# Packing the scores of a diagonal pair of key tiles into one run of PSUM columns

## The diff under test

In a diagonal pair, the scores of the second tile leave out the 128 queries that can't reach it, and start at column 0 of the second bank. So the scores of the pair are one run of columns, 0 to 896 or 256 to 640 of the two banks, and the exponential reads and writes that run as one access instead of two. The triangle's matmul, the value matmuls and GpSimd's mask follow the new places. One small product on VectorE, four columns times a factor per partition, becomes a product with the factor broadcast.

```diff
                         for e in range(2):
                             kt = 2 * kp + e
-                            m = pe.matmul(bank(b + e, lo), lhsT=KT[:, head, 128 * kt:128 * kt + 128], rhs=QZ[c][:, head, lo:512],
+                            if e == 0 or i < 0:
+                                out, first = bank(b + e, lo), lo
+                            else:
+                                out, first = bank(b + 1, 0, 384 - lo), lo + 128
+                            m = pe.matmul(out, lhsT=KT[:, head, 128 * kt:128 * kt + 128], rhs=QZ[c][:, head, first:512],
                                           start=True, stop=i < 0 or mask_after(t))
                         if i >= 0 and not mask_after(t):
-                            for e in range(2):
-                                m = pe.matmul(bank(b + e, lo + 128 * e, lo + 128 * e + 128), lhsT=ident, rhs=negmask, start=False, stop=True)
+                            for out in (bank(b, lo, lo + 128), bank(b + 1, 0, 128)):
+                                m = pe.matmul(out, lhsT=ident, rhs=negmask, start=False, stop=True)
...
+                            early = 128 * (kt - 4 * t) if e and i >= 0 else 0
                             for q in range(max(0, kt - 4 * t), 4):
+                                at = 512 * e + 128 * q - early
                                 m = pe.matmul(bank(bo + q // 2, 129 * (q % 2), 129 * (q % 2) + 129),
-                                              lhsT=PT[v % 3][:, 512 * e + 128 * q:512 * e + 128 * q + 128], rhs=Vb[:, kt, head, 0:129],
+                                              lhsT=PT[v % 3][:, at:at + 128], rhs=Vb[:, kt, head, 0:129],
...
-                        src = PS[:, 1024 * (U % 2):1024 * (U % 2) + 1024].rearrange("p (e q) -> p e q", e=2)[:, :, lo:512]
-                        dst = PT[v % 3].rearrange("p (e q) -> p e q", e=2)[:, :, lo:512]
-                        act.activation(out=dst, in_=src, func=AF.Exp, bias=kq2[:, 16 + p // 2:17 + p // 2], scale=SM_SCALE).then_inc(
+                        hi = 896 - lo if i >= 0 else 1024
+                        act.activation(out=PT[v % 3][:, lo:hi], in_=PS[:, 1024 * (U % 2) + lo:1024 * (U % 2) + hi], func=AF.Exp, bias=kq2[:, 16 + p // 2:17 + p // 2], scale=SM_SCALE).then_inc(
...
-                        dve.tensor_scalar_mul(out=rs2, in0=rs1, scalar1=neglam).then_inc(rvec.sem, rvec.one(T, p, 1))
+                        dve.tensor_tensor(out=rs2, in0=rs1, in1=neglam.broadcast_to([128, 4]), op=ALU.mult).then_inc(rvec.sem, rvec.one(T, p, 1))
...
-                        both = PT[v % 3][:, lo:lo + 512 + 256].rearrange("p (a b) -> p a b", b=128)[:, 0:6:5, :]
+                        both = PT[v % 3][:, lo:lo + 1024 - 2 * lo].rearrange("p (a b) -> p a b", a=2)[:, :, 0:128]
```

## What the kernel has to compute

```python
D_MODEL, BATCH, SEQ, HEAD_DIM, N_HEADS, V_DIM = 1024, 16, 2048, 64, 8, 128
def block(args):                       # 128 queries at a time
    qi, i = args
    s = jnp.einsum('bqchd,bkchd->bchqk', qi, k).astype(jnp.float32) * sm_scale
    qpos = i * Q_BLOCK + jnp.arange(Q_BLOCK)
    mask = kpos[None, :] <= qpos[:, None]
    s = jnp.where(mask, s, jnp.finfo(jnp.float32).min)
    p = jax.nn.softmax(s, axis=-1)
    attn = p[:, 0] - lam_full * p[:, 1]
    return jnp.einsum('bhqk,bkhe->bqhe', attn.astype(v.dtype), v)
```

## Baseline

| | |
|---|---|
| time, median of 3 runs | 3290.56 us (3286.41 to 3291.81) |
| profiled execution: its time, span of its slowest core | 3287.94 us, 3286.4 us |
| busy: PE, DVE, ACT, POOL | 93%, 60%, 51%, 34% |
| chain that ended last: PE, ACT, DVE, issue | 65%, 15%, 9%, 6% |
| score matmuls (L605) | x1280, 355.6 us busy |
| exponentials (L875) | x640, 613.2 us busy |
| value matmuls (L630) | x4352, 354.3 us busy |
| mask products (L1483) | x128, 83.0 us busy |

### One profiled run, no edit

The page is one execution under the profiler, slowest core; times in us unless marked ns, Lnnn a source line. Parts: engine busy times, 40 slices in busy tenths (PEclk is TensorE's granted clock), DMA queues, the critical chain, the costliest instruction groups (busy, mean ns, idle before and its releaser), DMA issues.

```text
span 3286.4 us, 51672 instructions; the slowest of 8 cores (3279.3 to 3286.4 us)
## 1 busy us (share of the span) xinstructions
PE 3041.7 (93%) x17728; PEld 1539.9 (47%) x17728; DVE 1981.6 (60%) x2773; ACT 1669.1 (51%) x2141; POOL 1111.3 (34%) x1113
## 2 busy tenths in 40 slices
PE   3999999898989899999999999997898989999997
PEld 0444444555555554444444444444555555444443
DVE  6686783566343356559857858637463524672971
ACT  2462341438585864446346324325658588452642
POOL 4363241312222324236526624312213232340631
PEclk9999999989999999999999999998999999999998
DMA  6343453461506024456447434452350510553634
GB/s 146 58 82 57 69 95 60 78 101 18 90 7 98 2 49 83 82 99 138 74 77 158 74 69 77 85 93 50 65 92 13 85 20 14 84 88 60 126 62 96
DMA packets 72747, 244.17 MB, mean 74 GB/s; under 512 B 8080, under 2 KB 8720, under 8 KB 72496
## 3 DMA queue, kind: packets, MB, share of 16 engines
q0 software_dynamic: 53776, 206.95, 38.1%
q1 hardware_dynamic: 17568, 31.81, 3.3%
q10 hardware_dynamic: 1152, 2.10, 0.2%
HBM read 430.85 MB, written 16.78 MB: 136 GB/s over the span
## 4 chain that ended last, share of the span: by engine, by line
PE 65%; ACT 15%; DVE 9%; issue 6%; POOL 2%; DMA 1%; ACTq 0%; SPq 0%; DVEq 0%; POOLq 0%
PE PS L423 30%; PE PS L468 17%; ACT arena L875 14%; DVE arena L933 6%; PE PS L545 6%; PE PS L398 3%; PE PS L573 3%; PE PS L605 2%; PE PS L343 1%; DVE H L933 1%; PE PS L530 1%; DVE xTs L933 1%; POOL arena L1373 1%; ACT arena L767 1%; PE PS L630 0%
## 5 line engine op out<-in xcount | busy, mean ns | idle before, releaser
L423 PE MATMUL PS<-H,ring 128*128 128x512 bf16 x5632 | 1228.8, 380 | 29.1 <-DVE arena L933 21.9
L933 DVE SCALAR_TENSOR_TENSOR arena<-PS,vecs,arena 128x1023 f32<-128x1023 f32 x704 | 891.0, 1278 | 205.8 <-ACT uh L770 126.9
L423 PEld LDWEIGHTS PS<-H,ring 128*128 128x128 bf16 x5632 | 549.9, 98 | 699.3 <-issue 45.6
L767 ACT ACTIVATE arena<-PS,vecs 128x1024 f32<-128x1024 f32 x352 | 423.7, 1204 | 530.4 <-PE PS L423 529.2
L875 ACT ACTIVATE arena<-PS,kq 128x1024 bf16<-128x1024 f32 (+1 forms) x640 | 613.2, 1027 | 57.8 <-PE PS L605 31.6
L468 PE MATMUL PS<-arena 128*128 128x512 bf16 x2816 | 623.4, 380 | 7.6 <-DMA arena<-wdn 3.4
L1425 POOL TENSOR_TENSOR arena<-arena 128x1024 bf16<-128x1024 f32 x176 | 416.3, 2365 | 590.0 <-ACT arena L753 589.5
L468 PEld LDWEIGHTS PS<-arena 128*128 128x128 bf16 x2816 | 275.6, 98 | 342.4 <-issue 13.1
L605 PE MATMUL PS<-arena 128*128 128x512 bf16 (+1 forms) x1280 | 355.6, 360 | 75.2 <-ACT arena L875 73.1
L630 PE MATMUL PS<-arena 128*128 128x129 bf16 x4352 | 354.3, 221 | 30.3 <-POOL arena L1483 17.4
L630 PEld LDWEIGHTS PS<-arena 128*128 128x128 bf16 x4352 | 290.6, 98 | 151.3 <-issue 61.9
(11 more groups left out here) (111 smaller groups left out, 2352.8 us busy)
## 6 DMA issues: line engine op xcount, KB each, us to landing
ring<-wup POOLq DMA_DIRECT2D x176, 512.0 KB, 5.5
arena<-wdn POOLq DMA_DIRECT2D x64, 704.0 KB, 7.2
xTs<-xT SPq DMA_DIRECT2D x64, 256.0 KB, 8.6
ring<-wk POOLq DMA_DIRECT2D x32, 512.0 KB, 6.2
ring<-wq POOLq DMA_DIRECT2D x32, 512.0 KB, 7.7
ring<-wv POOLq DMA_DIRECT2D x32, 512.0 KB, 5.7
ring<-wo POOLq DMA_DIRECT2D x32, 512.0 KB, 5.5
outT<-xTs SPq DMA_DIRECT2D x56, 256.0 KB, 4.5
```

What stands on the lines that cost most here:

```text
L423: m = pe.matmul(bank(2 * p + half), lhsT=w[:, kc, 128 * part:128 * part + 128], rhs=H[half][:, kc, :], start=kc == 0, stop=kc == 7)
L767: act.activation(out=y, in_=PS[:, 1024 * p:1024 * p + 1024], func=AF.Identity, bias=vcol(C_CB + l * 44 + ch), scale=vcol(C_CW + (l * 3 + 2 ...
L933: return dve.scalar_tensor_tensor(out=out, in0=in0, scalar=scalar, in1=in1, op0=op0, op1=op1)
```

## On the chip

New time over old: 0.9949, so faster.

The changed kernel takes 3272.62 us, median of 6 runs, against 3290.61 us: the ratio is 0.9949, 95% interval [0.9935, 0.9962], so 12.5 to 21.4 us less. The forecast was 3278.5 us (3268 to 3287). The profiled execution took 3272.36 us; core 6, whose rows are shown before, has a span of 3270.6 us, 15.8 less than before. Runs in which the cores of one die ran at a lower clock are left out of the ratios and of the experiments' times, which leaves a single time for two of these; without them the two medians here are 3271.98 and 3290.56 us.

A forecast was written before the change was run, and what follows sets the result against it. ScalarE was taken to set the pace past t = 0, VectorE at t = 0. 10.3 us from long exponentials at t = 1 to 3 plus 2 us at t = 0, about 12 us, gave 3278.5 us, range 3268 to 3287.

The forecast's parts named there:

- The direction: Whole kernel: faster by over 0.2% given 0.78, within 0.2% 0.18, slower 0.04.
- That half of the removed columns, the short exponential's, would not count: End of each pass: the next scores wait for the long exponential's banks, so shortening the short one only lengthens ScalarE's idle time.
- 10.3 us for the long exponential at t = 1 to 3 (96 passes at 0.107 us): Attention stages past t = 0: 128 fewer columns in each pass's long diagonal exponential count fully, 10.3 us.
- GpSimd's mask: Masking of diagonal pairs: its new stride was claimed to be worth nothing on the path.
- That the narrower score matmul is worth nothing on the path outside t = 0: Second tile's score matmul in diagonal pairs: its 128 fewer columns were put at nothing on the path.
- That VectorE hides most of the gain at t = 0, leaving 2 us: t = 0 stages: VectorE, busy 36.19 of 45.00 us, hides most of the 32 passes' possible gain; 2 us remain.
- The estimate of 0.16 us a pass: t = 0 stages: each of 32 passes could gain about 0.16 us, before what VectorE hides.
- this multiply, which the prediction had put at nothing: VectorE's small product with the factor broadcast: claimed to be worth nothing on the path.
- the way to the other side: Projections behind t = 0: TensorE's granted clock falls longer, eating the 12 us and a little more, 3293 us; slower given 0.04.

## Review

### Why the prediction was right, and where its sum was short

The direction and the mechanism held, and the time came out inside the range. The main cause: a pass through the key tiles ends in a long and a short diagonal exponential, and the long one, 896 columns where it read 1024, takes 1005 ns where it took 1112. In the stages t = 1 to 3 the exponential behind it starts as soon as ScalarE is free, so all of that comes out of the pass: 96 passes at 0.107 us are 10.3 of the 16.2 us by which the attention stages became shorter. With the long one packed alone the kernel took 3273.04 us against 3272.36 in the profiled execution with both, and the passes were as short; with the short one packed alone it took 3285.77 against 3286.99 us before, ratio 0.9996 [0.9985, 1.0007], and the passes at t = 1 to 3 stayed as they were.

**That half of the removed columns, the short exponential's, would not count: right.** The next pass's first scores must wait until the long exponential has released its two banks, the two score matmuls take 0.59 us, and at t = 1 the next exponential starts 0.99 to 1.00 us after the short one's start, whether that is 0.68 or 0.57 us long. Shortening it moved ScalarE's idle time from 0.31 to 0.42 us a pass, in the profile's total from 31.6 to 40 us, and the length of the pass not at all. So 27 us of ScalarE's work became a gain of 16, and some of that came from elsewhere.

**10.3 us for the long exponential at t = 1 to 3 (96 passes at 0.107 us): right for that term.** At t = 2 and 3 the passes fell by 0.105 us and the four stages by 7.3 us together; 64 times 0.107 is 6.8. GpSimd's mask, which acts there and got a new stride, was put at nothing, and its products took as long as before (82.7 us busy, 83.0 before).

**That the narrower score matmul is worth nothing on the path outside t = 0: wrong at t = 1.** There a pass fell by 0.160, not 0.107 us. The long exponential waits for its own scores and the masks' matmuls: it started 1.10 us after the exponential before it, against 1.01 where nothing holds one up. The 128 columns that the second score matmul lost brought this to 1.05. With the scores alone computed at the old width it was 1.11 again, and the pass 4.01 instead of 3.96 us. In 32 passes that is 1.7 us. The profile's idle column does not show this wait: consecutive exponentials overlap by 0.10 us, and a wait shorter than that lies under the end of the previous instruction.

**That VectorE hides most of the gain at t = 0, leaving 2 us: wrong in size.** The estimate of 0.16 us a pass was right (2.115 to 1.955 us; 2.008 with the old score width). But VectorE's busy share, 36.19 of 45.00 us, was read as if it held up nearly every pass, and it holds up a part of them. Passes 1 to 6 of the 16 gave 0.9 us in either sequence, as ScalarE's and TensorE's alternation sets five of them. Passes 10 to 13 gave nothing by the packing: three of them became shorter by 0.16 us each, and the next, the longest of the stage, went from 9.05 to 9.38 us on core 6. All four took 15.37 us before, 15.23 after, and as much with either exponential packed alone; with VectorE's multiply put back in the changed kernel they took 15.37. So VectorE sets them, and the 0.14 us are its shorter multiply's. 32 passes at 0.16 would be 5.1 us; 3.8 came out, some 0.4 of it by this multiply, which the prediction had put at nothing.

Together: 3.8 at t = 0, 5.1 at t = 1 and 7.3 at t = 2 and 3 are 16.2 us, where the prediction had 2, 3.4 and 6.9. As the way to the other side the prediction named the clock: the lighter t = 0 stage would let TensorE's granted clock stay low for longer, into the projections behind it, and that would eat the whole gain. Something of the kind came, at a tenth of that size. The stretch behind the t = 0 stage became 0.55 us longer in each sequence, 1.1 us in all (means of the cores). In sequence one the mean clock of the 18 us behind the stage was 0.91 on every core before; after, the four cores at 0.81 took 67.96 us for the stretch and the four at 0.99 or 1.00 took 67.12 to 67.15. That the lighter stage caused this was not tested by itself.

### What to carry to other kernels

Columns taken from an engine that sets the pace count only where the next instruction waits for that engine; behind a short instruction that already ends early they only lengthen a wait. To find such places, read the starts of consecutive instructions and compare the steps, not the busy times and the idle column: an engine whose instructions overlap can wait for another one without a line that says so. And a busy share over a stage doesn't tell how many of its passes an engine holds up; list the passes before pricing a gain away, and look for a lower clock behind the stage as well as in it.

### What the runs showed of the hardware

The exponential's length goes by its columns, and two runs of columns cost no more than one. Medians at t = 0 are 1114, 1007 and 573 ns for 1024, 896 and 384 columns in one run; a line through the longest and the shortest gives 681 ns at 512 columns, and 512 columns in two runs took 680. From 1024 to 896 and from 512 to 384, 128 columns cost 107 ns, which is 0.836 ns a column. The Trainium skill (ScalarE: Activation LUTs, What ACT_TABLE_LOAD costs) gives 280 ns and 0.833 ns a column for an activation whose bias is one value per partition: estimated by it, 384 columns would be 600 ns and 896 be 1026, and the trace is about 20 to 30 ns lower with nearly the same slope. The page also lets consecutive activations overlap by about 93 ns; here the trace has them 1.11 us long and 1.01 apart.

The same four columns times a factor per partition took VectorE a median of 230 ns with the factor as a scalar operand and 163 with the factor broadcast as a second tensor. With the scalar operand put back the passes at t = 1 took the same 3.957 us; passes 10 to 13 at t = 0, with two such products, took 0.14 us more.
